# Channel sums for LayerNorm statistics, later gates, earlier down products, and residual loads behind copies, in a two-layer encoder trunk

**Trace summary.** One profiled execution on the slowest core, in us unless ns is written; L12 is line 12 of the kernel. 1 busy time (PEld: TensorE's weight loads), 2 busy tenths in 40 slices (PEclk: granted clock), 3 DMA queues, 4 the chain that ended last, 5 costly groups with the idle time before them and its releaser, 6 DMA issues.

```text
span 1508.8 us, 25794 instructions; the slowest of 8 cores (1499.5 to 1508.8 us)
## 1 busy us (share of the span) xinstructions
PE 1412.0 (94%) x9834; PEld 952.2 (63%) x9834; DVE 919.0 (61%) x1619; ACT 783.2 (52%) x1374; POOL 154.5 (10%) x284
## 2 busy tenths in 40 slices
PE   4999389899999999999999999999999999999997
PEld 2667246566666666666656665666666666666666
DVE  4456378677652386762268667748686226786647
ACT  2445565778731487760155345328776017676236
POOL 2010010111100111110000110001111010121100
PEclk9999789999999999999999999999999999999998
DMA  9364512654434344454524443435444563666312
GB/s 139 49 114 140 141 29 43 101 84 71 71 62 77 55 83 71 71 89 62 88 43 71 71 71 60 71 53 84 71 74 76 83 89 64 115 103 125 77 39 76
DMA packets 76965, 118.90 MB, mean 79 GB/s; under 512 B 5520, under 2 KB 40128, under 8 KB 76848
## 3 DMA queue, kind: packets, MB, share of 16 engines
q0 software_dynamic: 59696, 99.82, 41.5%
q1 hardware_dynamic: 17152, 17.44, 4.0%
HBM read 200.21 MB, written 8.39 MB: 138 GB/s over the span
## 4 chain that ended last, share of the span: by engine, by line
PE 80%; DVE 8%; DMA 3%; SPq 3%; ACT 3%; issue 2%; POOL 0%; DVEq 0%; ACTq 0%; POOLq 0%
PE ps L422 57%; PE ps L627 15%; PE ps L649 4%; SPq L1486 3%; DMA hb<-xT 2%; DVE hr L1012 2%; DVE zz L996 2%; PE ps L537 1%; PE ps L477 1%; DVE hr L1015 1%; DVE cb L1295 1%; DVE arena L1305 1%; PE ps L511 1%; DMA ringB<-arena 1%; DVE cb L1298 1%
## 5 line engine op out<-in xcount | busy, mean ns | idle before, releaser
L422 PE MATMUL ps<-hb,ringA 128*128 128x344 bf16 (+9 forms) x5952 | 875.2, 309 | 35.1 <-DMA hb<-xT 22.3
L422 PEld LDWEIGHTS ps<-hb,ringA 128*128 128x128 bf16 x5952 | 582.8, 98 | 323.2 <-issue 41.0
L627 PE MATMUL ps<-arena,ringB 128*128 128x344 bf16 (+5 forms) x1584 | 230.2, 307 | 0.0
L856 ACT ACTIVATE gb<-ps,PT 128x344 bf16<-128x344 f32 (+5 forms) x264 | 144.1, 546 | 156.9 <-PE ps L422 143.1
L737 ACT ACTIVATE hb<-hr,PT 128x344 bf16<-128x344 f32 (+6 forms) x144 | 96.4, 670 | 228.8 <-DVE hr L1015 228.8
L627 PEld LDWEIGHTS ps<-arena,ringB 128*128 128x128 bf16 x1584 | 153.4, 97 | 76.3
L1351 POOL DMA_DIRECT2D ringA<-wA x130 | 92.8, 714 | 775.2 <-PE ps L422 579.0
L1246 DVE SCALAR_TENSOR_TENSOR hr<-hr,DT,ps 128x344 f32<-128x344 f32 (+5 forms) x72 | 41.0, 569 | 176.6 <-PE ps L627 176.6
L717 ACT ACTIVATE zz<-hr,DT 128x344 bf16<-128x344 f32 (+11 forms) x152 | 79.5, 560 | 127.0 <-DVE hr L1207 50.4
L1233 DVE SCALAR_TENSOR_TENSOR cb<-gb,PT,cb 128x1017 f32<-128x1017 bf16 (+3 forms) x60 | 77.2, 1287 | 105.8 <-ACT cb L859 105.8
L859 ACT ACTIVATE cb<-ps,DT,PT 128x330 f32<-128x330 f32 (+3 forms) x180 | 113.4, 630 | 0.0
(11 more groups left out here) (123 smaller groups left out, 1193.9 us busy)
## 6 DMA issues: line engine op xcount, KB each, us to landing
ringA<-wA POOLq DMA_DIRECT2D x130, 512.0 KB, 6.3
ringB<-wB POOLq DMA_DIRECT2D x27, 704.0 KB, 7.2
hb<-xT POOLq DMA_DIRECT2D x6, 688.0 KB, 36.1
hr<-xT SPq DMA_DIRECT2D x2, 2064.0 KB, 9.3
hr<-xT POOLq DMA_DIRECT2D x3, 1376.0 KB, 15.9
outT<-hr SPq DMA_DIRECT2D x2, 1376.0 KB, 6.4
hb<-wB POOLq DMA_DIRECT2D x10, 256.0 KB, 6.7
hr<-hr SPq DMA_DIRECT2D x64, 32.2 KB, 3.0
```

What stands on the lines that cost most here:

```text
L422: mm = pe.matmul(ps[b][:, 0:n], lhs(k), rhs(k), start=(k == 0), stop=(k == nk - 1))
L627: mm = pe.matmul(ps[bk][:, 0:b - a], w2[:, k, :], hid[:, k, a - lo:b - lo], start=(k == 0), stop=(k == NFC - 1))
L856: act.activation(out=gb[:, a - lo + 1:b - lo + 1], in_=ps[x][:, 0:n], func=AF.Identity, bias=pcol("ffn_b_up", l * 44 + j), scale=1.0) \
```

**Timings so far.**

| what | value |
|---|---|
| median of 3 runs | 1511.43 us (lowest 1511.03) |
| the profiled execution | 1510.53 us, slowest core's span 1508.8 us |
| TensorE busy | 1412.0 us, 94% |
| VectorE, ScalarE, GpSimd busy | 919.0 us (61%), 783.2 us (52%), 154.5 us (10%) |
| chain that ended last | TensorE 80%, VectorE 8% |
| 300 to 360 us (first feed-forward half) | TensorE 60.00 of 60 us, VectorE 43.39, ScalarE 46.20 |
| 170 to 200 us (first output projection) | TensorE 8.54 of 30 us, granted clock 0.60 |
| TensorE's wait for the last hidden chunk (L1222) | 4.7 us in 4 waits |

**Task.**

```python
for i in range(DEPTH):                       # 2 layers
    m = mixer_ab(h) if i % 2 == 0 else mixer_c(h)
    h = layer_norm(DEEPNORM_ALPHA * h + m)   # over the 1024 channels
    f = conv_glu(h)
    h = layer_norm(DEEPNORM_ALPHA * h + f)
return h[:, N_META:]

# mixer_ab: input projection; half of it GLU -> width-31 depthwise conv
#           -> LayerNorm -> silu, half window means; one output projection
# mixer_c:  y = bg * dwconv3(cg * v); y @ w_out
# conv_glu: (silu(dwconv3(h @ w_g)) * (h @ w_v)) @ w_down
```

**Patch.**

- The statistics of four halves (12 tiles: after the first mixer, second half; after the first feed-forward, first half; after the second mixer, second half; after the last feed-forward, first half) are added up over the channel blocks on VectorE in float32, and TensorE does one matmul for the mean and one for the squares. The sums of the biases stand in new columns (`ccs`).
- Background chains in feed-forward begin at unit 8 instead of 1, those in the second mixer at unit 3.
- The second mixer's gates of chunk j are computed after the products of chunk j+2; the weight groups are loaded in that order.
- The first 20 of 22 down products of the first output block of a feed-forward half stand in front of the last values.
- The residual loads of the second half on GpSimd's queue wait until the first half's copies back have landed, and `natural` of the first half is called two blocks at a time, earlier.

```diff
+M1_STEPS = [("p", 0), ("p", 1)] + [x for j in range(6) for x in (("p", j + 2), ("g", j))] + [("g", 6), ("g", 7)]
+M1_GROUP = {("p", j): g for j, g in enumerate((0, 1, 2, 4, 5, 7, 8, 10))}
+M1_GROUP.update({("g", j): (3, 6, 9, 11)[j // 2] for j in range(8)})
...
+SUMMED = ((0, 1), (1, 0), (2, 1), (3, 0))
...
+    zsum = sb("zsum", [128, 2, TW], BF16)
...
+    zsq = zz[:, :, :, :].rearrange("p a c w -> p (a c w)").bitcast(F32).rearrange("p (c w) -> p c w", c=NCH)
...
-        for i in range(4):
-            a_order += [GA_M1IN + 2 * i, GA_M1IN + 2 * i + 1, GA_M1IN + 8 + i]
+        a_order += [GA_M1IN + g for g in (0, 1, 2, 8, 3, 4, 9, 5, 6, 10, 7, 11)]
...
 
         def ln_stats(it):
             n = it.n
+            if it.summed:
+                pe.wait_ge(*at("zsum", it.key, "m"))
+                pe.wait_ge(*claim(it.bm, ("ln", it.key, "A", it.nch - 1)))
+                pe.matmul(ps[it.bm][:, 0:n], it.ones[:, :], zsum[:, 0, 0:n], start=True, stop=True).then_inc(*done("stat", it.key, "m"))
+                pe.wait_ge(*at("zsum", it.key, "q"))
+                pe.wait_ge(*claim(it.be, ("ln", it.key, "B", it.nch - 1)))
+                pe.matmul(ps[it.be][:, 0:n], it.ones[:, :], zsum[:, 1, 0:n], start=True, stop=True).then_inc(*done("stat", it.key, "e"))
+                return
             pe.wait_ge(*at("sq", it.key, it.nch - 1))
             if cast_by_act(it, it.nch - 1):
                 pe.wait_ge(*at("zb_act", it.key, it.nch - 1))
...
-            for _ in range(lead + 1):
+            for _ in range(4 if items[0].summed else lead + 1):
                 yield
             for it in items:
                 ln_stats(it)
...
-            value(NFC - 1, before)
             if l == 1 and h == 1:
+                for oc in range(3):
+                    nb = B0["f1", 1] + oc
+                    pe.wait_ge(*at(f"wB{nb % RB}", nb))
+                    if oc == 0:
+                        pe.wait_ge(*at("f_hid", 1, 1, NFC - 3, 2))
+                    where["down", 1, oc, ("s", 0)] = oc
+                    pe.wait_ge(*claim(oc, ("res", 3, oc, ("s", 0))))
+                    for k in range(NFC - 2):
+                        pe.matmul(ps[oc][:, 0:spans[0][1] - spans[0][0]], ringB[:, nb % RB, k, :], hid[:, k, spans[0][0] - lo:spans[0][1] - lo],
+                                  start=(k == 0), stop=False)
+                value(NFC - 1, before)
                 bg.drain()
                 last_down(lo)
                 return
+
+            def down(oc, x, ks):
+                a, b = tiles[x]
+                e = ("down", l, oc, 3 * h + x)
+                for k in ks:
+                    mm = pe.matmul(ps[where[e]][:, 0:b - a], ringB[:, (B0[s, h] + oc) % RB, k, :], hid[:, k, a - lo:b - lo],
+                                   start=(k == 0), stop=(k == NFC - 1))
+                return mm
             for oc in range(8):
                 nb = B0[s, h] + oc
                 pe.wait_ge(*at(f"wB{nb % RB}", nb))
-                w2 = ringB[:, nb % RB]
-                for x, (a, b) in enumerate(tiles):
+                if oc == 0:
+                    for x in range(3):
+                        where["down", l, 0, 3 * h + x] = x
+                        pe.wait_ge(*claim(x, ("res", 2 * l + 1, 0, 3 * h + x)))
+                        pe.wait_ge(*at("f_hid", l, h, NFC - 3, x))
+                        down(0, x, range(NFC - 2))
+                    value(NFC - 1, before)
+                for x in range(3):
                     e = ("down", l, oc, 3 * h + x)
-                    bk = next_bank(e)
-                    pe.wait_ge(*claim(bk, ("res", 2 * l + 1, oc, 3 * h + x)))
-                    for k in range(NFC):
-                        if oc == 0 and k in (0, NFC - 1):
-                            pe.wait_ge(*at("f_hid", l, h, NFC - 2 + (k > 0), x))
-                        mm = pe.matmul(ps[bk][:, 0:b - a], w2[:, k, :], hid[:, k, a - lo:b - lo], start=(k == 0), stop=(k == NFC - 1))
-                    mm.then_inc(*done(*e))
+                    if oc == 0:
+                        pe.wait_ge(*at("f_hid", l, h, NFC - 1, x))
+                        down(0, x, range(NFC - 2, NFC)).then_inc(*done(*e))
+                    else:
+                        bk = next_bank(e)
+                        pe.wait_ge(*claim(bk, ("res", 2 * l + 1, oc, 3 * h + x)))
+                        down(oc, x, range(NFC)).then_inc(*done(*e))
                     bg.unit()
                 slab_end[nb] = e
 
...
                 for oc in range(8):
-                    if p == 0:
-                        if oc < 3:
-                            nb = B0["f1", 1] + oc
-                            pe.wait_ge(*at(f"wB{nb % RB}", nb))
-                        else:
-                            pe.wait_ge(*at(f"slab{oc}", "all"))
-                        if oc == 0:
-                            pe.wait_ge(*at("f_hid", 1, 1, NFC - 1, 2))
+                    if p == 0 and oc >= 3:
+                        pe.wait_ge(*at(f"slab{oc}", "all"))
+                    if p == 0 and oc == 0:
+                        pe.wait_ge(*at("f_hid", 1, 1, NFC - 1, 2))
                     e = ("down", 1, oc, ("s", p))
-                    bk = next_bank(e)
-                    pe.wait_ge(*claim(bk, ("res", 3, oc, ("s", p))))
-                    for k in range(NFC):
+                    begun = p == 0 and oc < 3
+                    bk = oc if begun else next_bank(e)
+                    if not begun:
+                        pe.wait_ge(*claim(bk, ("res", 3, oc, ("s", p))))
+                    for k in range(NFC - 2 if begun else 0, NFC):
                         lhs = ringB[:, (B0["f1", 1] + oc) % RB, k, :] if oc < 3 else slab_tile(oc, k)
                         mm = pe.matmul(ps[bk][:, 0:n], lhs, hid[:, k, a - lo:b - lo], start=(k == 0), stop=(k == NFC - 1))
                     mm.then_inc(*done(*e))
...
-                products(2 * ii, g)
-                products(2 * ii + 1, g + 1)
-                w = group(g + 2)
-                gates(2 * ii, 0, g + 2, w)
-                gates(2 * ii + 1, 1, g + 2, w)
+            for kind, j in M1_STEPS:
+                g = A0["m1", h] + M1_GROUP[kind, j]
+                if kind == "p":
+                    products(j, g)
+                else:
+                    gates(j, j % 2, g, group(g))
             out_proj(2, h, ybuf, A0["m1", h] + 12)
 
...
-        bg.begin(ln_chain(main_chain(0, 1)), stride=4)
+        bg.begin(ln_chain(main_chain(0, 1)), base=8, stride=4)
...
         units = itertools.count()
 
         def square(it, c):
+            if it.summed:
+                if c == 4:
+                    act.wait_ge(*at("zsum", it.key, "m"))
+                act.activation(out=zsq[:, c, 0:it.n], in_=it.src(c), func=AF.Square, bias=it.add(c)) \
+                    .wait_op(*at(*ln_source(it, c)), "sem-ge").then_inc(*done("sq", it.key, c))
+                return
             act.activation(out=it.zq[:, c, 0:it.n], in_=it.src(c), func=AF.Square, bias=0.0 if it.add(c) is None else it.add(c)) \
                 .wait_op(*at(*ln_source(it, c)), "sem-ge").then_inc(*done("sq", it.key, c))
             if cast_by_act(it, c):
...
-                square(items[0], c)
-            for _ in range(lead + 1):
-                yield
+            if items[0].summed:
+                yield
+                for c in range(4):
+                    square(items[0], c)
+                yield
+                for c in range(4, 8):
+                    square(items[0], c)
+                yield
+                yield
+            else:
+                for c in range(items[0].nch):
+                    square(items[0], c)
+                for _ in range(lead + 1):
+                    yield
             for q, it in enumerate(items):
                 ln_moments(it)
                 yield
...
                     if k >= 2:
                         ln_out(it, k - 2)
                     if q + 1 < len(items):
-                        for c in range(2 * k, min(2 * k + 2, it.nch)):
+                        k2 = k if not it.summed or k < 2 else k - 2 if k in (4, 5) else 4
+                        for c in range(2 * k2, min(2 * k2 + 2, it.nch)):
                             square(items[q + 1], c)
                     yield
 
...
-                products(2 * ii)
-                centre(2 * ii)
-                products(2 * ii + 1)
-                for x in range(3):
-                    bg.unit()
-                centre(2 * ii + 1)
-                for x in range(3):
-                    bg.unit()
+            for kind, j in M1_STEPS:
+                if kind == "p":
+                    products(j)
+                    if j < 2:
+                        centre(j)
+                else:
+                    for x in range(3):
+                        bg.unit()
+                    if j + 2 < 8:
+                        centre(j + 2)
 
...
             dve.wait_ge(*at(*ln_source(it, c)))
```

(109 more changed lines are left out.)

**Forecast.** The prediction took TensorE, at 94% of the span, to bound the kernel. Its terms, -25 + 4 - 11 - 17 + 9 = -40 us, gave 1471 us; it predicted 1472 us, range 1456 to 1491.

**Effect.** The kernel now needs 2.4% less time.

The changed kernel took 1475.72 us (median of four executions) against 1511.55 us of the kernel before beside it: a ratio of 0.9762, 95% interval 0.9747 to 0.9776. The profiled execution took 1475.26 us, its slowest core's span 1473.7 us.

A forecast was written before the change was run, and what follows sets the result against it.

The forecast's parts named there:

- the main term: Feed-forward statistics: in twelve tiles 16 ones-matmuls become 2, at 0.147 us each, so 25 us leave TensorE.
- two smaller terms: Waits at the first output projection, 11 us to go, and other TensorE waits, some 17 us to go.
- The price of the sums: Statistics on VectorE: six additions replace eight casts, about 6 us a tile, with 4 us allowed for late evictions.
- the late evictions: Summed tiles: VectorE, some 70% busy there, evicts late because of the additions; 4 us allowed.
- Steps drained after the half: Ends of halves: the summed chain's last steps miss the 156 units, up to 4 us at three ends, 9 us given back.
- The first output projection: TensorE's 23.1 us wait there for copies back to channel order: holding back residual loads frees about 11 us.
- The other waits: Mixer products 8.0 us, statistics casts 8.8, last hidden chunk 4.7: later gates, later chains, early down products take some 17 us.

**Why the prediction was right, and which of its terms were not.**

1472 us were forecast and 1475.7 measured, inside the range of 1456 to 1491; the direction and the main term held, two smaller terms did not.

**The main cause: 168 matmuls of the statistics are gone from TensorE.** The forecast took 25 us for them, at 0.147 us each, in stretches where TensorE does not idle. With just these matmuls put back, and VectorE still adding up the channels, the four feed-forward halves took 25.7 us more, and the kernel 1499.4 us on one die, where the changed kernel took 1471.7 and the one before 1508.4. With no tile summed (casts and 16 matmuls a tile again, all else as changed) it took 1494.6 us, so the sums bring 22.9 us after all that they cost elsewhere. In the trace with the matmuls back seven of them take 1.02 us from start to start, 0.146 us each, at a granted clock of 1.00, the 2.4 GHz level. By the Trainium skill (TensorE: Matmul & The Clock Gate, "Wait — 56ns, not 53.3ns?") matmuls follow each other at full clock after their columns at 2.4 GHz and 2.5 ns more, 0.146 us for 344 columns by estimate; the trace agrees.

**The price of the sums was sized well.** Six additions a tile were estimated at 6 us; they take 1.58 + 0.88 + 0.58 for the values and 1.58 + 0.88 + 0.52 for the squares, 6.0 us. Of the late evictions, put at 4 us, TensorE shows 4.7 us of waits for feed-forward products; with no tile summed they are gone. The widest addition, of 1376 elements, takes 1585 ns, where the forecast had 1.7 us. The Trainium skill (VectorE: DVE Perf Modes, "The TRN2 errata — SBUF-src ops pay a fixed extra latency per instruction") gives 151 cycles beside one a column at 0.96 GHz for such a float32 addition, 1591 ns by estimate; the trace agrees.

**Steps drained after the half: right in cause and size.** The forecast was 9 us at three stage starts, since the summed chain begins at unit 8 and has three more steps. TensorE waits 2.5, 2.5 and 5.0 us there for the last normalised tile. With no tile summed but the same later start, 2.1 of these 9.9 us were left. With a step every 3 units instead of 4 all steps fit and these waits went; but the feed-forward halves then took 45 us more in sum, since TensorE reached the statistics before VectorE had the sums (19.4 us of waits) and waited longer for evictions. The drained steps are the cheaper of the two.

**The first output projection: mis-sized.** The forecast took 11 us of the 23.1 us wait for the reordered copies off the end. The loads held back do free the copies (the slowest lands after 6.3 us instead of 10.7), the wait fell to 9.5 us and the stretch ahead is 8.1 us shorter, but the projection is 4.3 us longer; with the loads early and the reordering late again, as before the change, these two stages took only 4.5 us more. The failed step is that what the wait loses stays lost: VectorE had used the wait to begin the second half's normalisation, which now stands behind the reordering and runs between the evictions that TensorE needs (TensorE's waits for them rose from 2.0 to 6.5 us), and VectorE then stands 5.05 us for the second half's copies with evictions behind them.

**The other waits: 17 us of 21.5 were to go**, out of 8.0 in the second mixer, 8.8 for casts and 4.7 for the last hidden chunk. The 8.8 us for casts at chain starts went, and stayed away when the casts were put back with the later start of the chains; of the 4.7 us all but 0.5 went (with 0.9 us new for an eviction that follows). The later gates did not bring theirs: the 8.0 us, which were waits for the eviction of the gates, became 7.5, and with the old order back the two halves of that mixer took 0.2 and 0.8 us more. The step that failed is that a later gate has nothing to wait for: TensorE then waits 6.2 us for VectorE to evict the next products. Beside the 22.9 us of the sums and the 4.5 of the projection some 8 us of the gain are left; the later starts and the early down products were not undone one by one, so their shares of it are read from these waits and not shown by a run.

**Not forecast** was that the squares at the start of the first feed-forward also held TensorE, 7.4 us in one wait. That wait went, and one of 2.4 us for the last normalised tile stands there now. It made up for part of the two terms that were too large, so that the sum is closer than its parts; that is luck.

**What to carry to other kernels.**

Where an engine has no idle time, work taken off it comes back almost in full, even if it costs another engine more than it saves (here 27 us less on TensorE for 37 more on VectorE, and 22.9 us off the end), as long as the results are there when the first engine gets to them; price it by count and the spacing of the rows. A wait that is taken away is worth only what the waiting engine was not using it for: look at what the other engines did during the wait and where that work goes. When a wait is moved by reordering, ask which eviction is next in line on the same engine.

**What was not expected of the hardware's behaviour.**

How closely VectorE kept pace: it was busy 47.3 of 60 us (79%) between 300 and 360 us of the changed kernel, with 0.5 us of TensorE idle there. Taking the background steps every 3 units instead of 4, the same operations in all, cost 41 us: TensorE then waited up to 1.8 us for an eviction and up to 5.1 us for a sum. Yet VectorE was less busy than in the changed kernel, 42.3 against 47.6 of the first 60 us of the last feed-forward half (core 1). A busy share under 80% did not mean that denser steps fit: what counted was what stood ahead of a sum or an eviction in VectorE's order.
